# Casting the first layer's output weights: every second of sixteen chunks on ScalarE, the others on GpSimd

### Which function is being tuned?

```python
def gla_mixer(h, state0, norm_g, w_in, w_gate2, b_gate, out_norm_g, w_out):
    u = rmsnorm(h, norm_g)
    q, k, v, gate, g_low = jnp.split(u @ w_in, [...], axis=-1)
    log_a = jax.nn.log_sigmoid((g_low @ w_gate2 + b_gate)) / A_GATE_NORMALIZER
    o, state = gla_recurrence(q * A_HEAD_DK ** -0.5, k, v, log_a, state0)
    o = rmsnorm(o, out_norm_g).reshape(bsz, seq_len, BRANCH_WIDTH)
    return (o * jax.nn.silu(gate)) @ w_out, state
...
    new_cache_swa_k_sample = k_s[:, seq_s:]     # the old cache moved by 4 positions, and 4 new keys
    new_cache_swa_v_sample = v_s[:, seq_s:]
```

### Which lines change?

Which engine casts which chunk is set anew: ScalarE has chunks 1, 3, 5, 7, 9, 11, 13 and 15, GpSimd the eight others. ScalarE's first four stay at their four places in `slot_s`; the others are put at three places in the first main slot (`e_of(m) == 0`): ahead of the low-rank gate's copy, behind the two gate activations `lz`, and two behind the third head's readout. The ring of three buffers and the order of the loads stay as they are.

```diff
-    act_o = [n for n in range(NCO) if n % 3 == 1]
-    pool_o = [n for n in range(NCO) if n % 3 != 1]
+    act_o = [n for n in range(NCO) if n % 2 == 1]
+    pool_o = [n for n in range(NCO) if n % 2 == 0]
...
             if mid:
                 gate(t, 4 * e_of(m))
                 ro(t, m, 0)
+            if e_of(m) == 0:
+                cast_out(act_o[4])
             if front:
                 glt(t, f, bank[1])
             if mid:
                 v(t, m, 1)
             if front:
                 lz(t, f, bank[1])
-            if mid and e_of(m) == 0:
-                cast_out(act_o[4])
+            if e_of(m) == 0:
+                cast_out(act_o[5])
             if mid:
                 ro(t, m, 1)
                 gate(t, 4 * e_of(m) + 1)
...
                 v(t, m, 2)
                 ro(t, m, 2)
+            if e_of(m) == 0:
+                cast_out(act_o[6])
+                cast_out(act_o[7])
             if f + 1 < NA:
                 stats_a(f + 1)
```

### What did one profiled run look like?

How to read it: one execution, slowest core, us unless ns; L and a number is a source line. 1 busy time by engine, 2 the same in 40 slices (tenths; PEclk the granted TensorE clock), 3 DMA queues, 4 the chain that set the end, 5 groups by cost and what they waited for, 6 DMA issues and landing times.

```text
span 2732.6 us, 55893 instructions; the slowest of 8 cores (2702.8 to 2732.6 us)
## 1 busy us (share of the span) xinstructions
PE 2374.2 (87%) x14956; PEld 1146.0 (42%) x15227; DVE 1697.5 (62%) x3241; ACT 1596.5 (58%) x3463; POOL 1086.9 (40%) x1448
## 2 busy tenths in 40 slices
PE   5999779999999999999960388888888888888888
PEld 2443334444444444444430134444444444444444
DVE  5764445555555555565532277777777777777775
ACT  5642445555555555555533366666666666766664
POOL 2442522222222222222200255666666566565663
PEclk9788889999999999999995699999999999999998
DMA  8620411112221112122119400000000000000011
GB/s 274 210 91 16 158 73 62 67 62 72 75 68 63 62 63 66 63 66 73 61 43 306 155 17 32 30 28 31 32 30 27 32 32 32 32 32 32 17 59 53
DMA packets 69089, 191.27 MB, mean 70 GB/s; under 512 B 10529, under 2 KB 15137, under 8 KB 68722
## 3 DMA queue, kind: packets, MB, share of 16 engines
q1 hardware_dynamic: 68786, 187.68, 20.8%
HBM read 135.09 MB, written 56.62 MB: 70 GB/s over the span
## 4 chain that ended last, share of the span: by engine, by line
PE 49%; DVE 15%; issue 12%; ACT 11%; DMA 6%; POOL 5%; DVEq 1%; ACTq 1%; SPq 0%; POOLq 0%; another core or an unknown queue 0%
PE bank L577 21%; PE bank L823 7%; PE bank L1083 4%; PE bank L634 2%; ACT PT L1606 2%; DVE PT L2079 2%; DVE ssqB L2048 2%; DMA xtB<-b_w_in 2%; PE bank L623 1%; DVE sgateB L2067 1%; DMA Ss<-state_s 1%; ACT junkB L1530 1%; DVE qm1B L2056 1%; DVE onrmB L2095 1%; PE bank L797 1%
## 5 line engine op out<-in xcount | busy, mean ns | idle before, releaser
L577 PE MATMUL bank<-Wa_in,uTA 128*128 128x512 bf16 x2572 | 607.8, 380 | 10.2 <-DVE Ss L1862 2.8
L577 PE MATMUL bank<-Wb_in,uTB 128*128 128x512 bf16 x2047 | 489.0, 381 | 23.3 <-issue 10.3
L2259 POOL CAST Sbf<-S 128x512 bf16<-128x512 f32 x132 | 80.9, 614 | 783.8 <-DVE S L1831 783.8
L577 PEld LDWEIGHTS bank<-Wa_in,uTA 128*128 128x128 bf16 x2640 | 248.3, 98 | 302.1 <-issue 29.2
L1606 ACT ACTIVATE PT<-bank 128x512 bf16<-128x512 f32 x512 | 276.3, 592 | 109.9 <-PE bank L1032 105.2
L577 PEld LDWEIGHTS bank<-Wb_in,uTB 128*128 128x128 bf16 x2112 | 187.4, 98 | 257.6 <-issue 71.7
L1083 PE MATMUL bank<-Wb_out,ogTB 128*128 128x512 bf16 x960 | 234.4, 380 | 45.5 <-DVE recB L2091 28.5
L823 PE MATMUL bank<-Wa_out,ogTA 128*128 128x512 bf16 x1008 | 249.1, 382 | 2.5
L2079 DVE TENSOR_TENSOR PT<-PT,LU 128x1024 bf16<-128x1024 bf16 x256 | 192.4, 751 | 92.5 <-ACT PT L1606 91.2
L2365 POOL TENSOR_TENSOR ogB<-onrmB,sgateB 128x256 bf16<-128x256 f32 x256 | 191.6, 748 | 109.2 <-DVE onrmB L2095 106.1
L1838 DVE TENSOR_TENSOR sgateA<-bank,sigA 128x512 f32<-128x512 f32 x136 | 93.8, 689 | 172.1 <-ACT sigA L1397 171.7
(11 more groups left out here) (264 smaller groups left out, 4761.3 us busy)
## 6 DMA issues: line engine op xcount, KB each, us to landing
xtA<-x_main SPq DMA_DIRECT2D x33, 512.0 KB, 5.9
h1s<-xtA SPq DMA_DIRECT2D x33, 512.0 KB, 3.5
xtB<-h1s SPq DMA_DIRECT2D x33, 512.0 KB, 3.4
stg<-a_w_in SPq DMA_DIRECT2D x32, 512.0 KB, 7.8
Ss<-state_s SPq DMA_DIRECT2D x64, 256.0 KB, 6.0
st_s<-Ss SPq DMA_DIRECT2D x64, 256.0 KB, 2.7
xtB<-b_w_in SPq DMA_DIRECT2D x32, 512.0 KB, 7.3
y_main<-xtB SPq DMA_DIRECT2D x32, 512.0 KB, 2.7
```

What stands on the lines that cost most here:

```text
L577: mm = pe.matmul(bank[bankn][:, :], lhsT=t_uT[:, k, :], rhs=W[:, k, c0:c0 + 512], start=k == 0, stop=k == 7)
```

### What were the times without the change?

| what | value |
|---|---|
| time before, median of 3 runs | 2713.76 us (2712.28 to 2763.75) |
| the profiled execution's own time | 2734.45 us |
| its span on the slowest core (core 2) | 2732.6 us (other cores from 2702.8 us) |
| busy share: PE, DVE, ACT, POOL | 87%, 62%, 58%, 40% |
| PE busy in 325 to 360 us of the span | 26.95 of 35.00 us |
| PE busy in 360 to 368 us | 0.00 of 8.00 us |
| PE busy in 395 to 425 us | 29.67 of 30.00 us |
| moved by DMA in 316 to 368 us | 88 to 227 GB/s |

### What did the forecast say?

Bound, where the first main blocks start, by a chain of transfers, neither by the casts' busy time nor by TensorE. 2713.8 + 12 us, little recovered behind the wait, is about 2726; forecast 2725 us, range 2712 to 2737.

### Faster or slower?

The edit hardly moved the run time (+0.4%).

| | before | after |
|---|---|---|
| median of 6 runs each | 2713.32 us | 2724.76 us |
| ratio | | 1.004, 95% interval 1.0023 to 1.0058 |
| profiled execution: own time, span of its slowest core | 2734.45 us, 2732.6 us (core 2) | 2726.19 us, 2724.3 us (core 7) |

The changed kernel is slower by 0.4%, about 11 us.

What follows compares the result with a forecast made beforehand.

Steps and rivals of the forecast that it cites:

- a delay of about 12 us: Where the first main blocks start: the copies start about 12 us later than before, and the state follows with them.
- the state queues behind the copies: First main blocks' start: state loads, issued at 329.87, queue behind copies from 323.18; TensorE gets the state at 369.83, idle 14.12 us.
- the issue of the last chunk's load counts, and not the end of the last cast: In SyncE's issue order: what counts is when chunk 15's load can be issued, not when the last cast ends.
- the ring passes ScalarE's lateness on: Ring of three buffers: chunk 12's load waits for ScalarE's cast of chunk 9, ending at 327.5; before, chunk 15's until 322.73.
- the link that was named: In the ring: chunk 9 cast by 327.5, chunk 12 landed at 332.1, cast by GpSimd in 2.84 us at 334.9.
- GpSimd's three fewer casts buy nothing: Output weights' casts: GpSimd's three fewer casts, 8.5 us, gain nothing, since the ring holds it back.
- The outcome that was named as the strongest for the other side: Output weights' casts: GpSimd's own casts are the chain; everything 8.5 us forward, idle under 6 us, about 2705 us; no separate chance.
- ScalarE's added casts, put at 3.4 us, fall into TensorE's wait: First main blocks' start: ScalarE's three extra casts, about 3.4 us, delay TensorE only inside the 14 us it waits anyway.
- the place of the first readout of the first main block: First main block: ScalarE reaches chunk 9 only behind its first gate and readout, at about 326.3, casting in 1.13 us.
- the sum: First main blocks' start: chunk 9's cast, chunk 12's load (4.6 us) and GpSimd's cast (2.84 us) delay the copies about 12 us.

### Why was the prediction right?

The forecast was 2725 us, from a delay of about 12 us; measured were 2724.76 us and a ratio of 1.004. The main cause of the 11 us is that the new split delays the load of the last chunk, and with it eight copies in device memory that stand in the same queue ahead of the first state loads. In the profiles the copies start 8.9 us later behind the first cast (52.7 against 43.8 us, medians of the eight cores) and TensorE's first product with the state comes 8.7 us later, after a wait of 23.8 us instead of 14.1. That the total came out within 1 us of the forecast is in part luck: the delay was put too high, as the paragraph on sizes says.

**That the state queues behind the copies: shown.** From the issue of the first copy to the cast of the landed state it took 44.6 us before and 44.6 us after (medians of the eight cores). It also took 45.1 us with three of ScalarE's casts put one place earlier, where the state loads were issued 10.9 us behind the first copy instead of 5.6. With the copies moved to later slots the state load landed after 5.1 us instead of 38.7, TensorE's wait went, and the changed kernel took 2702.89 us. A rival is that the copies do not stand ahead of the state but share the DMA engines' bandwidth with it, and moving them would help then too. Against it stand the 45.1 us with the later issue, and that no copy was left over when the state had landed: on every core of the four profiles with the copies ahead, 57 to 111 GB/s were moved in the 8 us before GpSimd's cast of the state and none from 3.5 to 6.5 us behind its start. The Trainium skill (DMA: Bandwidth & Descriptors, section "Queues, rings and completion order") states that on each DMA engine the descriptors are consumed in ring order, though a later one may finish its write before an earlier one. The traces here agree with the order, with 38.7 us against 5.1 for the state loads.

**That the issue of the last chunk's load counts, and not the end of the last cast: shown.** With three of ScalarE's casts put one place earlier the last cast ended where it had (57.0 against 57.2 us behind the first cast), but the copies started 5.9 us earlier and TensorE got the state 6.0 us earlier. The other way round, the kernel before with nothing but that load held back took 0.28% longer, 7.6 us of the change's 11; there the last cast was held back with it, so that run shows what a late load costs but does not part the two by itself.

**That the ring passes ScalarE's lateness on: shown for the link that was named.** Chunk 9 went to ScalarE, which comes to it only behind the gate and readout of the first main block. Until then the load of chunk 12 cannot be issued. On the core shown of after the cast ends at 305.92 us of its span, chunk 12 lands 4.0 us later, GpSimd has meanwhile waited 7.12 us, and its cast, 2.84 us, ends at 312.72; the copies follow at 313.17.

**That GpSimd's three fewer casts buy nothing: right.** They turned into waits for loads, 31.5 us in the stretch against 17.2 before on the same core. The outcome that was named as the strongest for the other side, everything 8.5 us forward since GpSimd's casts were the chain, would have needed loads that were there in time.

**That ScalarE's added casts, put at 3.4 us, fall into TensorE's wait: borne out.** From ScalarE's first value copy of the first main block to the place of the wait TensorE took 37.4 us after the change and 35.8 before (medians of the eight cores); it comes there 1.6 us later and then waits 23.8 us for the state, so they cost nothing. With the copies out of the way in both kernels, so that no wait could hide the added work, TensorE's first product with the state came 3.1 us later with the new split (77.7 against 74.5 us behind the first cast), and the two took 2702.89 and 2701.3 us; their ratios to the kernel before, 0.9953 and 0.9944, have intervals that overlap, so how much of the 3.1 us stays in the time is open.

**Sizes.** The delay of the copies was put at 12 us and measured 8.9 in the profiles. The term that was too large is the place of the first readout of the first main block, which ScalarE's cast of chunk 9 stands behind: it was taken from one core of before, where it ended 46.6 us behind the first cast, and after the change it ended at 43.4 (median; before 45.5). That block began 2.1 us earlier (37.8 against 39.9 us, medians; before, the cores lay between 37.4 and 41.5). This is not the split's doing as far as the runs show: in the other four profiles, old split and new, the readout's median lay between 43.8 and 45.2 us. Counted on each core from the block's first value copy, the copies were delayed by 10.5 us (medians 4.5 and 15.0), close to the sum. The change, and the kernel before with the one load held back, delayed the copies by 8.9 and 5.1 us in the profiles and were slower by 10.9 and 7.6 us in the timed runs; with one profile of each, the 2 us or so between are left open. They do not arise in the 80 us behind the wait, which took as long as before (82.6 against 82.7 us).

### What carries over to other kernels?

When work is moved to another engine to spread load, ask for each buffer of a ring who frees it and where that engine will be in its own program by then: one late release holds back every transfer that is issued behind it. A bulk copy that nobody waits for still has a place in the queue; put it behind the loads that someone does wait for. Here moving eight such copies made the kernel before 0.56% faster, more than the two splits of the casts differ by, and it brought the two splits to within 2.4 us of each other, which the runs do not tell from nothing.

### What did the runs show of the hardware?

The eight copies inside device memory, 8 x 496 KB, and the loads next to them kept a queue occupied for some 45 us in every run that had them ahead of the state: from the first copy's issue to GpSimd's cast of the state behind them it took 44.6 us before and after the change, and 45.1 and 43.7 us in the two runs that issued the copies at other times (medians of the eight cores). During TensorE's wait after the change 100 GB/s were moved. The state loads without the copies ahead took 4.3 and 5.1 us.

The wait also cost TensorE about 2 us beyond its own length, whether it was 12.9 or 25.2 us long. In the 2 us behind it the granted clock was 0.50 on all cores of the four profiles with a wait, the lower of its two levels (1.2 GHz), and the first product with the state took 0.58 us; without a wait the clock was 1.00 there and the product took 0.39. From that product to GpSimd's cast of the second pair of states it took 18.0 to 18.6 us (medians) in these four and 16.1 us in the two without a wait.
